# Up and gate projections by seven block products instead of eight

### What is the reference?

```python
h2 = _rms(x, p['norm2']) * (1.0 + sc2) + sh2
u = h2 @ p['w_up']                                   # 544 x 1024 times 1024 x 2816
u_ext = jnp.concatenate([conv_prev.astype(u.dtype), u], axis=1)
conv = sum(u_ext[:, k:k + T] * p['conv_w'][k] for k in range(CONV_W)) + p['conv_b']
y = (jax.nn.gelu(conv) * (h2 @ p['w_gate'])) @ p['w_down']
x = x + g2 * y
```

### What was edited?

Feed-forward tiles are taken in pairs, and the product of a pair is seen as a two by two block product: weights (two halves of the width by two tiles) times activations (two halves of the width by two halves of the columns). Instead of eight block products the kernel makes seven (Strassen's scheme in Winograd's form), on sums and differences of the blocks; up and gate alternate as `m`, 22 in all. VectorE makes four weight sums a product, ScalarE rounds seven blocks of 128x512, GpSimd makes five of the low parts and VectorE two. VectorE makes the block sums of the activations once, in the opening, and five additions a product that put the results together; one further copy from PSUM is ScalarE's. Splitting the activations for the down product moves behind the last pairs. The short filler matmuls ahead of the opening are dropped.

```diff
-            for n in range(1, FT):
-                s = n % 2
-                behind(pe, a_ok[s], n // 2)
-                for j in range(2):
-                    pe.wait_ge(u_split, US + 2 * n + j + 1)
-                    for half in halves:
-                        for k in range(KD):
-                            w = slice(k * P, (k + 1) * P)
-                            last = split_product(span[2 * s + j][:, half], u_high[s][j][:, w], u_low[s][j][:, w],
-                                                 qk[:, k, half], feat[:, k, half], k == 0, k == KD - 1)
-                    last.then_inc(u_out, 1)
+            for m in range(2, M):
+                p, j = m // 2, m % 2
+                for q, dst in ((A11, bank_a), (S1, bank_c), (S2, bank_b), (S3, bank_e), (A22, bank_b), (A12, bank_a), (S4, bank_c)):
+                    weights_in(m, q)
+                    if q == A11:
+                        pe.wait_ge(c_ok[j], 5 * p)
...
+                    if q == A22 or q == A12:
+                        pe.wait_ge(c_ok[j], 5 * p + 1)
+                    if q == S4:
+                        pe.wait_ge(c_ok[j], 5 * p + 3)
+                    low, high = weight_set(m, q)
+                    for k in range(HK):
+                        w = slice(k * P, (k + 1) * P)
+                        last = split_product(dst[j], high[:, w], low[:, w], x_high[q][:, k, :], x_low[q][:, k, :],
+                                             k == 0 and q not in (A12, S4), k == HK - 1)
+                    last.then_inc(p_out, 1)
...
-            keep_busy(0, 6)
...
+            def weight_sums(m):
+
+                raw = {q: weight_set(m, q)[0] for q in range(7)}
+                v.wait_ge(ld_q[m % 2][0], 48 * (m // 2 + 1))
+                if set_before(m) is not None:
+                    v.wait_ge(p_out, p_count(set_before(m), S4))
+                v.tensor_tensor(raw[S1], raw[S3], raw[A22], ALU.add).then_inc(set_ok, 1)
+                v.wait_ge(set_ok, 6 * m + 1)
+                v.tensor_tensor(raw[S3], raw[A11], raw[S3], ALU.subtract).then_inc(set_ok, 1)
+                v.tensor_tensor(raw[S2], raw[S1], raw[A11], ALU.subtract).then_inc(set_ok, 1)
+                v.wait_ge(set_ok, 6 * m + 3)
+                v.wait_ge(ld_q[m % 2][1], 16 * (m // 2 + 1))
+                v.tensor_tensor(raw[S4], raw[A12], raw[S2], ALU.subtract).then_inc(set_ok, 1)
...
+            def first_part(m):
+                p, j = m // 2, m % 2
+                v.wait_ge(p_out, p_count(m, S2))
+                v.wait_ge(top_ok, top_count(m))
+                v.tensor_tensor(part_v[j], part_v[j], bank_b[j], ALU.add).then_inc(c_ok[j], 1)
+
+            def lower_right(m):
+                p, j = m // 2, m % 2
+                v.wait_ge(p_out, p_count(m, S3))
+                v.wait_ge(c_ok[j], 5 * p + 1)
+                v.tensor_tensor(part_u[j], part_v[j], bank_e[j], ALU.add).then_inc(c_ok[j], 1)
+                v.wait_ge(c_ok[j], 5 * p + 2)
+                v.tensor_tensor(c22[j], part_u[j], bank_c[j], ALU.add).then_inc(c_ok[j], 1)
+
+            def lower_left(m):
+                j = m % 2
+                v.wait_ge(p_out, p_count(m, A22))
+                v.tensor_tensor(c21[j], part_u[j], bank_b[j], ALU.add).then_inc(c_ok[j], 1)
+
+            def upper_right(m):
+                j = m % 2
+                v.wait_ge(p_out, p_count(m, S4))
+                v.tensor_tensor(c12[j], part_v[j], bank_c[j], ALU.add).then_inc(c_ok[j], 1)
...
+            for p in range(1, M // 2):
+                upper_right(2 * p - 1)
+                if p == 1:
+                    convolved(0, 0)
+                weight_sums(2 * p + 1)
+                first_part(2 * p)
+                gated_up(p - 1)
+                lower_right(2 * p)
+                lower_left(2 * p)
+                weight_lows(2 * p + 1)
+
+                upper_right(2 * p)
+                convolved(p, 1)
+                if p + 1 < M // 2:
+                    weight_sums(2 * p + 2)
+                first_part(2 * p + 1)
+                convolved(p, 0)
+                lower_right(2 * p + 1)
+                lower_left(2 * p + 1)
+                if p + 1 < M // 2:
+                    weight_lows(2 * p + 2)
+
+            for n in range(5):
+                act_rest(n)
+            upper_right(M - 1)
+            gated_up(M // 2 - 1)
+            for n in range(5, FT):
+                act_rest(n)
```

In the opening VectorE makes, one behind the other, the block differences and low parts of 128x1088 elements:

```diff
+            v.tensor_tensor(rounded(x_low[A11]), B11, high_part(x_high[A11]), ALU.subtract).then_inc(fl_ok, 1)
...
+            v.tensor_tensor(B11, B12, B11, ALU.subtract).then_inc(feat_ok, 1)
...
+            v.tensor_tensor(rounded(x_low[A12]), B21, high_part(x_high[A12]), ALU.subtract).then_inc(fl_ok, 1)
...
+            v.tensor_tensor(slot(1), B22, B11, ALU.subtract).then_inc(feat_ok, 1)
...
+            v.tensor_tensor(rounded(x_low[S1]), B11, high_part(x_high[S1]), ALU.subtract).then_inc(fl_ok, 1)
...
+            v.tensor_tensor(B21, B21, slot(1), ALU.subtract).then_inc(feat_ok, 1)
...
+            v.tensor_tensor(rounded(x_low[S2]), slot(1), high_part(x_high[S2]), ALU.subtract).then_inc(fl_ok, 1)
```

More of the change, by code:

```diff
@@ L373, in hybrid_layer @@
         stmp = [at(18352, NS), zf[:, 1088:1088 + NS]]
-        ys = [at(18352 + n * P, P, rows=NS) for n in range(6)] + [zf[0:NS, 8672 + n * P:8672 + (n + 1) * P] for n in range(2)]
+        ys = [at(18352 + n * P, P, rows=NS) for n in range(6)] + [cs[0:NS, 3760 + n * P:3760 + (n + 1) * P] for n in range(2)]
         act = at(0, FT, TOK)
@@ L455, in hybrid_layer @@
         y_out, yt_out = map(sem, ("y_out", "yt_out"))
[L456 removed]
+        p_out, cv_ok, cvd_ok, gel_ok = map(sem, ("p_out", "cv_ok", "cvd_ok", "gel_ok"))
+        set_ok = sem("set_ok")
+        c_ok = [sem(f"c_ok{j}") for j in range(2)]
+        top_ok = sem("top_ok")
         ut_t, ut_ok = sem("ut_t"), sem("ut_ok")
@@ L715, in _ @@
                                      "(r d) n -> d r n", d=DH)).then_inc(ld_w[s], 16)
+                if n == 2:
+                    sp.wait_ge(da_pe, 10 * TURNS)
+                    for c in range(4):
+                        load_quarter(0, c)
+                if n == 3:
+                    sp.wait_ge(v_free, TURNS)
+                    sp.wait_ge(da_dve, 12 * TURNS)
+                    sp.wait_ge(mx_t, TURNS)
+                    for c in range(4):
+                        load_quarter(1, c)
                 if n >= 4:
@@ L865, in square_sum, with weight_lows @@
                 pool.tensor_tensor(hacc, hsq[0] if n == 1 else hacc, hsq[n % 2], ALU.add).then_inc(vm_ok, 1)
+            def weight_lows(m, first=A11, end=A12):
+                for q in range(first, end):
+                    low, high = weight_set(m, q)
+                    pool.wait_ge(u_high_ok, UH + 7 * m + q + 1)
+                    pool.wait_ge(set_ok, 6 * m + (4 if q == S2 else 3))
+                    pool.tensor_tensor(rounded(low), low, high_part(high), ALU.subtract).then_inc(u_split, 1)
             for n in range(KD):
@@ L873, in _ @@
                     square_sum(n - 2)
+                if n >= 2:
+                    m = (n - 2) // 3
+                    weight_lows(m, *(((A11, S2), (S2, A22), (A22, A12))[(n - 2) % 3]))
             pool.wait_ge(vm_ok, NB + KD - 3)
             square_sum(KD - 2)
[L877 to L883, removed]
             for s in range(2):
@@ L1555, in _, with split_product @@
                 x_flips(k)
[L1557 to L1571, removed]
+            def split_product(dst, high, low, in_high, in_low, first, last):
+                pe.matmul(dst, rounded(high), rounded(in_high), start=first, stop=False, skip_group_check=True)
+                pe.matmul(dst, rounded(high), rounded(in_low), start=False, stop=False, skip_group_check=True)
+                return pe.matmul(dst, rounded(low), rounded(in_high), start=False, stop=last, skip_group_check=True)
@@ new lines, in product @@
+            def product(n):
+                s = n % 2
+                pe.wait_ge(w_split, n + 1)
+                if n < 2:
+                    pe.wait_ge(dt_act, TURNED + (KD + 1 if n else 4))
+                behind(pe, y_ok[s], n // 2)
+                for half in (left, right):
+                    for k in range(KD):
+                        w = slice(k * P, (k + 1) * P)
+                        last = split_product(span[s][:, half], w_high[s][:, w], w_low[s][:, w], qk[:, k, half], feat[:, k, half],
+                                             k == 0, k == KD - 1)
+                last.then_inc(y_out, 1)
@@ new lines, in down_open @@
+            def down_open():
+                pe.wait_ge(c_ok[0], 5 * (M // 2))
+                pe.wait_ge(top_ok, top_count(M - 2, True))
+                for k in range(FT):
+                    if k % KD == 0:
+                        pe.wait_ge(w_split, KD + k // KD + 1)
+                    pe.wait_ge(al_ok, k + 1)
+                    low, high = down_tile(0, k)
+                    for half in (left, right):
```

(73 more changed lines are left out.)

411 lines of the change are left out of this document (286 added, 125 removed).

### Where does the old version spend its time?

How to read it: one execution, slowest core, us unless ns; L and a number is a source line. 1 busy time by engine, 2 the same in 40 slices (tenths; PEclk the granted TensorE clock), 3 DMA queues, 4 the chain that set the end, 5 groups by cost and what they waited for, 6 DMA issues and landing times.

```text
span 968.7 us, 17136 instructions
## 1 busy us (share of the span) xinstructions
PE 895.4 (92%) x6878; PEld 749.4 (77%) x6878; DVE 346.0 (36%) x814; ACT 361.0 (37%) x748; POOL 328.9 (34%) x263
## 2 busy tenths in 40 slices
PE   2899999899977998887889999999999999999998
PEld 0545867687744545765679899999999999999997
DVE  2306414334748885633421453222222222300001
ACT  4115043513344786544242453333333333121120
POOL 0031230402359100433526454333333332425240
PEclk9799989999989999999899999999999999999999
DMA  9932442307455500783818322333333322342430
GB/s 315 348 151 88 157 147 87 135 1 185 116 175 148 151 2 1 220 253 95 212 45 273 76 66 88 87 89 88 88 87 88 89 87 83 83 122 76 131 84 24
DMA packets 129480, 117.29 MB, mean 121 GB/s; under 512 B 13923, under 2 KB 107812, under 8 KB 129172
## 3 DMA queue, kind: packets, MB, share of 16 engines
q1 hardware_dynamic: 124682, 100.64, 34.6%
q0 software_dynamic: 4720, 15.55, 5.1%
HBM read 110.88 MB, written 9.45 MB: 124 GB/s over the span
## 4 chain that ended last, share of the span: by engine, by line
PE 82%; DVE 6%; DMA 4%; ACT 3%; issue 2%; POOL 1%; SPq 1%; DVEq 0%; ACTq 0%; POOLq 0%
PE bank L1559 15%; PE bank L1560 15%; PE bank L1561 15%; PE bank L912 6%; PE bank L1023 3%; PE bank L1244 3%; PE bank L1005 3%; PE bank L991 3%; PE bank L998 3%; DMA z<-in_w_ada_dram 2%; PE bank L1361 2%; PE bank L957 2%; PE bank L1331 1%; POOL room_r L788 1%; PE bank L1039 1%
## 5 line engine op out<-in xcount | busy, mean ns | idle before, releaser
L1560 PE MATMUL bank<-feat_r,ring_r 128*128 128x272 f32 x672 | 193.7, 288 | 0.0
L1559 PE MATMUL bank<-qk_r,ring_r 128*128 128x272 f32 x672 | 193.5, 288 | 0.0
L1561 PE MATMUL bank<-qk_r,ring_r 128*128 128x272 f32 x672 | 193.2, 288 | 0.0
L881 POOL TENSOR_TENSOR ring_r<-ring,ring_r 128x1024 fp32r<-128x1024 f32 x44 | 108.9, 2478 | 146.6 <-ACT ring_r L2001 146.6
L1561 PEld LDWEIGHTS bank<-qk_r,ring_r 128*128 128x128 f32 x672 | 126.5, 188 | 0.0
L1559 PEld LDWEIGHTS bank<-qk_r,ring_r 128*128 128x128 f32 x672 | 126.3, 188 | 0.0
L1560 PEld LDWEIGHTS bank<-feat_r,ring_r 128*128 128x128 f32 x672 | 126.0, 187 | 0.0
L2001 ACT ACTIVATE ring_r<-ring 128x1024 fp32r<-128x1024 f32 x44 | 46.2, 1052 | 90.1 <-DMA ring<-in_w_gate_dram 88.8
L858 POOL DMA_DIRECT2D z<-in_cache_kv_dram x64 | 34.2, 536 | 117.8 <-PE bank L912 78.8
L2609 DVE SCALAR_TENSOR_TENSOR z<-bank,conv,z 128x511 f32<-128x511 f32 x22 | 16.5, 750 | 133.8 <-ACT z L2028 133.8
L912 PE MATMUL bank<-cs,room 128*128 128x128 f32 (+3 forms) x296 | 42.3, 286 | 18.9 <-DMA room<-in_nsa_norm_dram 11.6
(11 more groups left out here) (478 smaller groups left out, 2008.9 us busy)
## 6 DMA issues: line engine op xcount, KB each, us to landing
ring<-in_w_ada_dram SPq DMA_DIRECT2D x8, 2048.0 KB, 8.9
ring<-in_w_up_dram SPq DMA_DIRECT2D x22, 512.0 KB, 3.8
ring<-in_w_gate_dram SPq DMA_DIRECT2D x22, 512.0 KB, 3.8
ring<-in_w_in_dram SPq DMA_DIRECT2D x3, 2048.0 KB, 9.1
room<-in_cache_kv_dram SPq DMA_DIRECT2D x32, 192.0 KB, 3.5
ring<-in_cache_kv_dram SPq DMA_DIRECT2D x27, 192.0 KB, 4.7
z<-in_w_ada_dram SPq DMA_DIRECT2D x2, 2048.0 KB, 20.4
z<-in_cache_kv_dram POOLq DMA_DIRECT2D x64, 64.0 KB, 4.7
```

Source lines behind the costliest of these rows:

```text
L881: pool.tensor_tensor(rounded(low), low, high_part(high), ALU.subtract).then_inc(u_split, 1)
L1559: pe.matmul(dst, rounded(high), rounded(x_high), start=first, stop=False)
L1560: pe.matmul(dst, rounded(high), rounded(x_low), start=False, stop=False)
L1561: return pe.matmul(dst, rounded(low), rounded(x_high), start=False, stop=last)
```

### What were the times without the change?

| what | before |
|---|---|
| median of 3 runs | 966.14 us (961.53 to 969.94) |
| span of the profiled execution | 968.7 us |
| PE busy | 895.4 us (92%), 6878 matmuls |
| DVE busy | 346.0 us (36%) |
| ACT busy | 361.0 us (37%) |
| POOL busy | 328.9 us (34%) |
| share of PE in the chain that ended last | 82% |

### What was expected?

The prediction took TensorE to bound the kernel where the change acts: 33 us saved, less 4 us for bank waits and 5 us for the opening, gave 24 us off 966, so 942 us, range 931 to 954.

### Faster or slower?

Run time went up by 4.3%.

The change made the kernel slower: 1007.09 us (median of 4 runs, 1001.79 to 1011.56) against 965.45 us, a ratio of 1.043 with a 95% interval of 1.038 to 1.047. The profiled execution has a span of 1009.9 us.

What follows compares the result with a forecast made beforehand.

Steps and rivals of the forecast that it cites:

- What is removed: Up and gate products: 264 matmuls go over 22 products, and 33 us with them, all on the path.
- What is added goes mostly to idle engines: Up and gate products: GpSimd's and VectorE's added work fits within the 10.5 us of a product's 84 matmuls.
- VectorE's load of 9.1 us a product: Up and gate products: weight operations, additions, convolution and gating take VectorE 9.1 us of 10.5.
- GpSimd's 6 us: Up and gate products: five low parts, half as wide as the 2.39 us ones, cost GpSimd about 6 us.
- Only about 1.5 us of slack; I allow 4 us: Up and gate stage: VectorE's additions free PSUM banks for TensorE with little slack; 4 us lost over the stage.
- The opening, 5 us: Opening: TensorE waits for VectorE's eight or so serial operations of about 1.3 us and the first recombination, about 5 us lost.
- The start of the down product, about even: Down product: 2.4 us of waiting for GpSimd's low parts go; VectorE's splitting of activations gives about as much back.
- The other side: Slower case: VectorE, in order and almost full, holds every product up by 2.5 us, 55 us in all: 988 us; chance 0.04.

Runs made afterwards that it cites:

- the best version: First version with all parts together plus three order changes (GpSimd's odd-product operations after gating, two bank-freeing additions earlier): 958.51 us, 0.988 of the kernel before.
- first version with all parts together: The change with two weight low parts on GpSimd from the fourth product, convolution behind additions, new opening and down start: 961.59 us, 0.993 of the kernel before.
- versions with VectorE full: Versions with VectorE busy 59.3 of 60 us: the change with all seven low parts on VectorE from the third product, 974.25 us, and the best version, 958.51 us.

### Why was the prediction wrong?

The forecast was 942 us and the kernel took 1007. The main cause: where an operation of GpSimd on SBUF and an operation of VectorE with both operands in SBUF meet, the later one waits for the other, and the change put 1.27 us operations on GpSimd and two-operand work on VectorE into the same 10.5 us. (The change computes the feed-forward tiles in pairs; a pair is an up and a gate product, and twenty products follow the two of the opening.) With GpSimd's operations cut to 16 of 512 columns, and TensorE reading the high part in place of these low parts so that its work stayed the same, the twenty products took 211.8 us and not 254.6, and the kernel 958.9 us. With GpSimd's five low parts given to VectorE, which then had 3.4 us more to do in each product, the twenty took 224.4 us, 30 us less, and the kernel 974.3 us.

- **What is removed: right.** 264 matmuls went, worth 33 us at 0.125 us. The 264 matmuls are one eighth of those of the up and gate products. Where VectorE kept up (GpSimd all but idle) TensorE ran 481 matmuls in 60 us at full clock, so the saving was there to be had.
- **"What is added goes mostly to idle engines": the step that failed.** Each engine's load was summed by itself, with durations from the kernel before, where next to nothing collided: its splitting step with two SBUF operands (0.73 us) fell between GpSimd's operations, and those of its convolution and gating steps that did run beside them had one operand in PSUM. The change moved most of these operands to SBUF, and the prediction kept the 0.75 us. From the kernel before (VectorE, then GpSimd):

```profile
720.24 0.75 DVE L2609 SCALAR_TENSOR_TENSOR z<-bank,conv,z 128x511 f32<-128x511 f32 x1 [6.34 <-ACT z L2028]
723.37 0.72 DVE L2600 TENSOR_TENSOR room_r<-room,z_r 128x544 fp32r<-128x544 f32 x1 [1.27 <-ACT z_r L2037]
...
718.29 2.40 POOL L881 TENSOR_TENSOR ring_r<-ring,ring_r 128x1024 fp32r<-128x1024 f32 x1 [3.50 <-ACT ring_r L2001]
724.36 2.39 POOL L881 TENSOR_TENSOR ring_r<-ring,ring_r 128x1024 fp32r<-128x1024 f32 x1 [3.67 <-ACT ring_r L2001]
```

VectorE's load of 9.1 us a product was no bad estimate (16.5 us a pair, 8.3 a product, with GpSimd all but idle) and GpSimd's 6 us neither (2.55 us for two operations when alone). The two loads are not independent: beside GpSimd VectorE's work became 21.0 us a pair, with a 32-column step at 1.28 us and not 0.25, and GpSimd's operation took 1.58 us on average and not 1.27.
- **"Only about 1.5 us of slack; I allow 4 us": the term that was mis-sized.** The twenty products took 254.6 us, 44.6 more than their matmuls. Each pair lost 3.0 to 3.3 us to a wait for the addition that frees a bank, standing behind a convolution that the collisions had stretched from 2 to 5.5 us, and more to the granted clock of 0.50 that followed the stall. With only that convolution moved behind the additions the twenty took 237.5 us.
- **The opening, 5 us: too low by 10 us.** Products one and two and the wait for the third took 36.4 us, where their 168 matmuls at 0.125 us and the 5 us allowed make 26. The cause was the same, with the clock at 0.50 in 560 to 565 us as a second one: with GpSimd's part of the opening on VectorE and the fillers back it took 29.6 us, and the fillers 1.8 us ahead of it. With an addition moved ahead of two low parts it took 25.7 us, but the first pair behind it then took 4.1 us more, so that this last step won nothing. The two causes were not separated.
- **The start of the down product, about even: wrong by 10 us.** I compared 0.73 us of splitting a tile with 0.75 us of matmuls; beside GpSimd's low parts of the down weights, 2.4 us each, the splitting took 1.5 us or more. With the first tile's low parts on VectorE and the second tile's made later the first tile took 20.3 us and not 30.6.
- **Not foreseen.** The output projection, which now carries the splitting for the first two products on GpSimd, has a stall of 2.2 us on a low part that came too late. The third tile of down weights was loaded behind the wait for the convolution tails, and TensorE waited 2.5 us for it; loaded ahead of it, with the new start of the down product, the rest of the down product took 126.3 us and not 130.2.
- **The other side was named, with its size but not its mechanism.** "VectorE held every product up by 2.5 us" gave 988 us at a chance of 0.04; the hold-up was 2.2 us a product, the time 1007. An engine forecast at 9.1 of 10.5 us, with banks to free in between, deserved a larger chance than that.

The trace agrees with the Trainium skill, GPSIMD Engine Reference, section "Key points", which says that GpSimd "Shares its SBUF interfaces with VectorE — contention with DVE instructions in a 2-port perf mode or with two SBUF inputs": VectorE's additions with one operand in PSUM kept 0.43 us through GpSimd's bursts, those with two in SBUF did not. The page gives no size there; here a colliding operation mostly waited for the other engine's whole operation (2.39 us for a 32-column step that began 0.1 us behind a GpSimd operation of 2.46 us).

### What carries over to other kernels?

Add up GpSimd's SBUF time and VectorE's time in operations with two SBUF operands as if they were one engine's, and check whether a VectorE operation of a few columns can afford to wait for a whole GpSimd operation; if not, let VectorE do the work itself, or give it an operand from PSUM. A duration read beside an idle GpSimd, or from a form with an operand in PSUM, does not hold for the two-SBUF form beside a busy one. When an engine does work that frees a PSUM bank, put nothing that may be stretched ahead of it: a stall of TensorE costs its own length and then a stretch at the lower clock. When a change of order shortens one stage, look at the next one too: the wait may only have moved. One eighth fewer matmuls was worth 33 us here by their count, and about 10 us were left (958.5 us against 968.6) in the best version after the other engines' bill.

### What did the runs show of the hardware?

- A VectorE step of 128x32 elements took 0.24 us alone and 1.28 us beside GpSimd; 128x512 of GpSimd took 1.27 to 1.30 us alone (two in 2.55 us) and up to 1.8 us beside VectorE. Either engine can be the one that waits. Here VectorE's operation began first and kept its 0.69 us, and GpSimd's took 1.74:

```profile
677.01 0.69 DVE L2802 TENSOR_TENSOR cs<-cs,gr 128x512 f32<-128x512 f32 x1
...
677.12 1.74 POOL L949 TENSOR_TENSOR ring_r<-ring,ring_r 128x512 fp32r<-128x512 f32 x1 [5.39 <-DVE gr L2799]
```

- The rule of two operands is not the whole of it: a one-operand step of VectorE in SBUF (scale and shift, 128x512) took 0.91 us while GpSimd worked (once) and 0.53 us when it was idle (three times). ScalarE's 0.83 us for 544 columns did not change.

```profile
L2834 DVE TENSOR_SCALAR feat<-feat,gain,mod x1: 914/914/914, 562.6 to 562.6; 128x512 f32<-128x512 f32 x1
```

```profile
L2836 DVE TENSOR_SCALAR feat<-feat,gain,mod x3: 532/533/536, 558.9 to 559.8; 128x512 f32<-128x512 f32 x3
```

(The source view of one line, min/median/max ns, of the change and of the first version with all parts together.)

- VectorE makes a 128x512 low part in 0.62 us when several follow one another, half of GpSimd's time, so that moving work from GpSimd to VectorE shortened the time that both need.
- Stalls of TensorE of 3.0 to 3.3 us were each followed by a stretch at a granted clock of 0.50 (9 matmuls started in 2 us and not 16). Stalls of 2.2 us were followed by one every second time. Stalls of 1.0 us, and of 1.3 us in the versions with VectorE full, left the clock at 1.00.
